# Two full attentions: outputs by channel in both, and a new order of ScalarE and VectorE

## The edit

The second attention takes the form of the first: pairs of one head and two query tiles, probabilities divided before the transposes, product by channel, gated by GpSimd (the last by VectorE). Its products use bank 6 alone, and bank 7 joins 4 and 5 for transposes. On even steps TensorE runs three groups of transposes, on odd steps one after the product. In both attentions the order of ScalarE's and VectorE's work within two steps is new; TensorE's order in the first is as before.

```diff
+                u["prob"] = a_probs[s % 3]
+                if "q_rest" not in more:
+                    u["product"] = ps[:, 6, 0:2 * P]
...
-                for st in range(ST):
-                    for h in range(HEADS):
+                for st, h, e in ((a, b, c) for a in range(0, ST, 2) for b in range(HEADS) for c in range(2)):
...
+            b["t_ring"] = itertools.cycle((4, 5, 7) if b["n"] else (4, 5))
+
+        def turned_in(b, s):
+            if b["n"] == 0:
+                return (1, s - 3), (0, s - 2)
+            return ((0, s - 2),) if s % 2 else ((1, s - 3), (0, s - 2), (1, s - 2))
...
 # TensorE
-                        if not later and paired(s - 4):
-                            pair = (s - 4) // 2
-                            pe.wait_ge(pair_emptied[l], pair + 1)
-                            for e, v in enumerate(pair_units(pair)):
-                                inc(pe.matmul(units[v]["o"], pair_out[:, pair % 2, e * P:(e + 1) * P],
-                                              fold[:, :], start=True, stop=True), pv_done[l])
...
+                        first_turned = [x for x in turned_in(b, s) if x != (0, s - 2) or s % 2 == 0]
+                        for part, x in first_turned:
+                            if begun(x):
+                                transposes_part(x, part)
+                        if paired(s - 4):
+                            u = units[s - 4]
+                            lag = 8 if b["n"] == 0 else 6
+                            if begun(s - lag):
+                                pe.wait_ge(o_freed_dve[l], units[s - lag]["o_count"])
...
+                        if s % 2 and begun(s - 2):
+                            transposes_part(s - 2, 0)
...
 # ScalarE, both attentions
-                            if later and begun(s - 2):
-                                x, c = s - 2, (s - 2) % U_MAX
-                                act.wait_ge(sums_set[l], x + 1)
-                                some = units[x]["prob"][:, 0:HALF]
-                                inc(act.activation(some, some, ACT.Copy, scale=rs[:, c:c + 1]), first_scaled[l])
                             if begun(s - 1):
                                 exps(s - 1, u0)
-                            if begun(s - 2 - later):
-                                high_part(s - 2 - later, 1)
...
+                            if s % 2:
+                                if begun(s - 2):
+                                    first_scale(s - 2)
+                                if begun(s - 3):
+                                    high_part(s - 3, 1)
+                                if begun(s - 1):
+                                    first_scale(s - 1)
+                                if begun(s - 4):
+                                    pair_half((s - 4) // 2)
+                            elif begun(s - 3):
+                                high_part(s - 3, 1)
+                            if begun(s - 2):
+                                high_part(s - 2, 0)
...
 # VectorE, first attention
+                            if begun(s):
+                                maxima(s, u0)
+                            if s % 2:
+                                if begun(s - 1):
+                                    sum_inverse(s - 1)
+                                if begun(s - 3):
+                                    rest_part(s - 3, 1)
+                                if begun(s - 6) and s != u1 + 5:
+                                    pair_added((s - 6) // 2)
+                            else:
+                                if begun(s - 3):
+                                    rest_part(s - 3, 1)
+                                if begun(s - 1):
+                                    sum_inverse(s - 1)
...
+                            if begun(s - 2):
+                                rest_part(s - 2, 0)
...
 # VectorE, second attention
                         if begun(s):
                             maxima(s, u0)
...
+                        if s % 2:
+                            if begun(s - 1):
+                                sum_inverse(s - 1)
+                            if begun(s - 3):
+                                rest_part(s - 3, 0)
+                                rest_part(s - 3, 1)
+                            if begun(s - 4):
+                                pair_added((s - 4) // 2)
+                            if begun(s - 2):
+                                rest_part(s - 2, 0)
+                        else:
+                            if begun(s - 3):
+                                rest_part(s - 3, 1)
+                            if begun(s - 1):
+                                sum_inverse(s - 1)
...
 # GpSimd: the loop of the first attention, now for both
+                    if t == branches[1]["merge_tiles"][1]:
+                        attention_rows(branches[1], iter(()))
```

More of the change, by code:

```diff
@@ L389, in build, with tgroup, t_bank @@
         t_counts = {"dve": 0, "act": 0}
-        def tgroup(who):
+        tbanks, tbank_before, tbank_used = [], [], {}
+        def tgroup(who, bank=None):
+            g = len(tgroups)
+            bank = 4 + g % 2 if bank is None else bank
             t_counts[who] += 1
             tgroups.append((who, t_counts[who]))
-            return len(tgroups) - 1
+            tbanks.append(bank)
+            tbank_before.append(tbank_used.get(bank))
+            tbank_used[bank] = g
+            return g
+        def t_bank(g):
+            return tbanks[g]
         def wait_tbank(eng, g, l):
-            if g >= 2:
-                who, n = tgroups[g - 2]
+            if tbank_before[g] is not None:
+                who, n = tgroups[tbank_before[g]]
                 eng.wait_ge((t_freed_dve if who == "dve" else t_freed_act)[l], n)
@@ L458, in build @@
                 u0 = len(units)
-                for st in range(ST):
-                    for h in range(HEADS):
[L461 to L464, removed]
+                for st, h, e in ((a, b, c) for a in range(0, ST, 2) for b in range(HEADS) for c in range(2)):
+                    kv = h // 2
+                    unit(bq_stack[:, h, (st + e) * P:(st + e + 1) * P], bk_stack[:, kv, 0, :], None,
+                         plain_chunks(lambda j: vb[j][:, kv, :]), "dve", st=st + e, head=h,
+                         k_rest=bk_stack[:, kv, 1, :])
                 b["passes"].append(dict(tiles=t, units=(u0, len(units))))
@@ L585, in paired @@
                 return u0 <= s < u1 and s % 2 == 1
-            def tiles_of(s):
-                count, more = divmod(s + 1 - u0, HEADS)
-                return range(count - 1, count) if begun(s) and more == 0 else range(0)
             for s in range(u0, u1 + 6):
-                yield s, begun, paired, tiles_of
-        LATER = (1, 0)
+                yield s, begun, paired
         def product_rows(pair):
@@ L611, in gated_last @@
             return units[2 * pair]["st"] == ST - 2
-        def plan_dense(b):
[L614 to L619, removed]
+        for b in branches[:2]:
+            b["t_ring"] = itertools.cycle((4, 5, 7) if b["n"] else (4, 5))
[3 more added lines that the diff above has]
+            return ((0, s - 2),) if s % 2 else ((1, s - 3), (0, s - 2), (1, s - 2))
+        def plan_dense(b):
+            for s, begun, paired in dense_steps(b):
+                for part, x in turned_in(b, s):
                     if begun(x):
-                        units[x]["groups"].append((tgroup("dve"), units[x]["chunks"][4 * part:4 * part + 4]))
-            return y
+                        units[x]["groups"].append((tgroup("dve", next(b["t_ring"])), units[x]["chunks"][4 * part:4 * part + 4]))
+            return []
         def rows_order(i):
@@ L994, in value_transposes @@
                     for i, wi in enumerate(idx):
-                        ins = pe.transpose(ps[0:rows, 4 + g % 2, i * P:(i + 1) * P],
+                        ins = pe.transpose(ps[0:rows, t_bank(g), i * P:(i + 1) * P],
                                            window_tokens(p["windows"][wi], STRIDES[p["g"]] if "g" in p else 1),
@@ L1440, in _ @@
                     pe.wait_ge(exp_done[l], b["passes"][-1]["units"][1])
-                    last_y = b["y"][-1] if n else units[u1 - 1]["groups"][-1][0]
+                    last_y = b["y"][-1] if n >= 2 else units[u1 - 1]["groups"][-1][0]
                     pe.wait_ge(t_freed_dve[l], tgroups[last_y][1])
@@ L1591, in exps @@
                         src = u["logits"]
-                        back = 3 if "q_rest" in u else 2
-                        if s - back >= u0:
-                            act.wait_ge(t_ready[l], units[s - back]["groups"][-1][0] + 1)
+                        if s - 3 >= u0:
+                            act.wait_ge(t_ready[l], units[s - 3]["groups"][-1][0] + 1)
                     else:
@@ L1651, in empty_values @@
                     empty_group(g, dst[0:rows, idx[0]:idx[0] + len(idx), :],
```

(52 more changed lines are left out.)

76 lines of the change are left out of this document (20 added, 56 removed).

## What the kernel has to compute

```python
def dense_attention(q, k, v):          # per block of queries
    logits = jnp.einsum("bqkgd,bskd->bkgqs", q_blk, k) * scale
    p = jax.nn.softmax(logits, axis=-1)
    return jnp.einsum("bkgqs,bskd->bqkgd", p, v)

for l in range(DEPTH):                 # DEPTH = 2
    ...
    y_a = dense_attention(q_a, k_a, v_a)    # branch 0
    y_b = dense_attention(q_b, k_b, b_v)    # branch 1
    ...
    y = concat([y_a, y_b, y_c, y_d]) * silu(gate_path)
    branch = einsum("bsnc,ncd->bsnd", y, w_branch[l])
    x = x + sum(gates * branch) @ w_out[l]
```

## Baseline

| | before |
|---|---|
| time, median of 3 | 2694.71 us (2693.75 to 2695.38) |
| the profiled execution | 2694.94 us |
| its span | 2693.1 us |
| PE busy | 2639.2 us (98%) |
| DVE busy | 1293.0 us (48%) |
| ACT busy | 1041.6 us (39%) |
| POOL busy | 893.0 us (33%) |
| chain that ended last | PE 90%, DVE 4%, ACT 4% |

### Its profile

How to read it: one execution, slowest core, us unless ns; L and a number is a source line. 1 busy time by engine, 2 the same in 40 slices (tenths; PEclk the granted TensorE clock), 3 DMA queues, 4 the chain that set the end, 5 groups by cost and what they waited for, 6 DMA issues and landing times.

```text
span 2693.1 us, 36416 instructions
## 1 busy us (share of the span) xinstructions
PE 2639.2 (98%) x13804; PEld 2213.6 (82%) x13804; DVE 1293.0 (48%) x2703; ACT 1041.6 (39%) x2142; POOL 893.0 (33%) x634
## 2 busy tenths in 40 slices
PE   9999999999999999999999999999999999999998
PEld 7788788878888878888887878788888888888887
DVE  5673467522444365533346735585234343555323
ACT  4583116511444525521226821174024445355111
POOL 3373420033433341223324624201333342322232
PEclk9999999999999999999999999999999999999999
DMA  6001110021111231111420011100211113211122
GB/s 195 16 9 36 51 36 20 1 63 47 43 47 43 69 91 40 40 40 57 145 68 13 4 47 40 46 11 10 61 45 46 48 43 95 65 40 30 50 103 93
DMA packets 201416, 138.04 MB, mean 51 GB/s; under 512 B 20968, under 2 KB 187496, under 8 KB 201208
## 3 DMA queue, kind: packets, MB, share of 16 engines
q1 hardware_dynamic: 186236, 129.14, 16.9%
q10 hardware_dynamic: 15008, 6.56, 0.9%
HBM read 120.77 MB, written 19.10 MB: 52 GB/s over the span
## 4 chain that ended last, share of the span: by engine, by line
PE 90%; DVE 4%; ACT 4%; issue 1%; POOL 0%; DMA 0%; ACTq 0%; POOLq 0%; DVEq 0%; SPq 0%
PE ps L974 25%; PE ps L937 10%; PE ps L939 10%; PE ps L938 10%; PE ps L1251 5%; PE ps L1178 4%; PE ps L1204 3%; PE ps L1040 3%; PE ps L1042 3%; PE ps L1041 3%; PE ps L1151 3%; PE ps L1152 2%; PE ps L1163 2%; ACT prob L1606 1%; PE ps L1495 1%
## 5 line engine op out<-in xcount | busy, mean ns | idle before, releaser
L2475 POOL CAST wh<-wraw 128x1024 fp32r<-128x1024 f32 (+3 forms) x148 | 167.3, 1130 | 1531.2 <-PE ps L939 758.0
L937 PE MATMUL ps<-xh,wh 128*128 128x512 f32 x1072 | 420.2, 392 | 2.2 <-ACT pt_split L1833 2.2
L939 PE MATMUL ps<-xh,wl 128*128 128x512 f32 x1072 | 417.4, 389 | 0.0
L938 PE MATMUL ps<-xl,wh 128*128 128x512 f32 x1072 | 417.1, 389 | 0.0
L2477 POOL TENSOR_TENSOR wl<-wraw,wh 128x1024 fp32r<-128x1024 f32 (+3 forms) x148 | 389.3, 2630 | 11.9
L974 PE MATMUL ps<-xh,wh 128*128 128x512 f32 x912 | 373.1, 409 | 2.6 <-DVE yl L2097 1.1
L974 PE MATMUL ps<-xh,wl 128*128 128x512 f32 x912 | 363.5, 399 | 0.0
L974 PE MATMUL ps<-xl,wh 128*128 128x512 f32 x912 | 362.7, 398 | 0.0
L1661 ACT ACTIVATE gs<-ps 128x512 f32<-128x512 f32 x96 | 57.0, 598 | 518.5 <-PE ps L939 515.2
L937 PEld LDWEIGHTS ps<-xh,wh 128*128 128x128 f32 x1072 | 201.3, 188 | 43.7 <-ACT pt_split L1833 3.0
L939 PEld LDWEIGHTS ps<-xh,wl 128*128 128x128 f32 x1072 | 201.2, 188 | 42.3
(11 more groups left out here) (315 smaller groups left out, 5217.8 us busy)
## 6 DMA issues: line engine op xcount, KB each, us to landing
wraw<-in_w_in_dram SPq DMA_DIRECT2D x128, 512.0 KB, 3.9
acc<-in_x_dram SPq DMA_DIRECT2D x16, 512.0 KB, 7.4
wraw<-in_w_branch_dram SPq DMA_DIRECT2D x64, 128.0 KB, 3.9
wraw<-in_w_out_dram SPq DMA_DIRECT2D x16, 512.0 KB, 3.5
dil_out<-cst ACTq DMA_DIRECT2D x96, 66.0 KB, 1.6
toep<-toep_row SPq DMA_DIRECT2D x16, 256.0 KB
xres<-acc SPq DMA_DIRECT2D x8, 512.0 KB, 2.6
acc<-xres SPq DMA_DIRECT2D x8, 512.0 KB, 7.9
```

The lines of the kernel that those rows point to most:

```text
L937: pe.matmul(dst, ah, bh, start=i == 0, stop=False)
L938: pe.matmul(dst, ah, bl, start=False, stop=False)
L939: last = pe.matmul(dst, al, bh, start=False, stop=i == len(ks) - 1)
L2475: inc(pool.tensor_copy(high, raw), w_hi[l])
```

## Expected

The prediction took TensorE to bound both full attentions, with ScalarE becoming tightest in the second. It summed 2694.7 - 10 (second attention's pairs) + 4 (its start) - 2 (first attention) = 2686.7 us, range 2678 to 2695.

## On the chip

Run time went down by 1.2%.

| | before | after |
|---|---|---|
| time, median | 2694.83 us (2693.75 to 2695.38) | 2663.02 us (2661.88 to 2663.56) |
| ratio, 95% interval | | 0.9881 [0.9867, 0.9896] |
| the profiled execution | 2694.94 us | 2663.23 us |
| its span | 2693.1 us | 2661.4 us |

The granted TensorE clock is 0.997 in both profiles, so it explains nothing here.

The account below looks back on a forecast made before the run.

Parts of the forecast that it names:

- TensorE bounds both attentions, nearly without a gap: Both full attentions: TensorE is busy nearly without a gap, so only work taken off it or a wait before it matters.
- little waits: First attention: TensorE's work is unchanged and a scaling fills ScalarE's 1.13 us idle before the product; 2 us gained, both layers.
- Taking off the folds and output transposes shortens the pair: Second attention: dropping folds (0.39 us) and output transposes (some 0.1 us a pair) leaves about 5.8 us of TensorE a pair.
- ScalarE becomes the tightest, at about 5.95 us a pair: Second attention: ScalarE's added scalings set 5.95 us a pair, a gain of 0.3 us; 10 us over both layers.
- The start of the second attention costs 4 us more: Start of the second attention: first transposes also wait for the inverse and a 1.56 us scaling; 2 us a layer, 4 us.
- The way to slower that was named: Second attention: even steps' transposes wait for scalings and banks, 6.5 us a pair instead of 6.26, about 2706 us; slower: 0.11.

## Review

### Why the direction was right and the size wrong

The main cause of the measured 31.8 us is the new order of ScalarE's and VectorE's work. In the first attention, where TensorE's products are the same, it gave 13.5 us. The second attention gave 17.3 us, and there the order decided whether the work taken off TensorE paid at all: with the second attention's new form but the old orders the kernel took 2701.8 us, 6.8 us more than before; the new orders in both attentions then brought it to 2671.7 us, 30.1 us less; the third transposes bank, with VectorE's order for it and GpSimd's earlier gating, brought the last 8.7 us, to 2663.0 us. The second attention needs both, form and order: the new orders with the old form were not run there, but by an estimate from the starts of the matmuls only about 0.4 us a pair was waiting, and 0.53 us was won.

That the kernel became faster, as forecast, does not bear out the forecast's reason: the form that takes work off TensorE made it slower by itself. Of the 24 us by which the forecast fell short, 11.5 us are the first attention, about 7 us the pairs of the second and about 3 us its start.

- **"TensorE bounds both attentions, nearly without a gap", so that "little waits" in the first: wrong, and the step that cost most.** The forecast counted 2 us for the first attention; it gave 13.5 us. The evidence was busy time and the idle marks of matmuls. In 78 us of that stage TensorE counted as busy for 76.61 us and ran 499 matmuls; after the change it ran 529 in the same stretch. A pair took 6.93 us and now takes 6.45 us with the same products. The forecast even used two emptyings of the product 7.03 us apart, and read from them only that ScalarE had 1.13 us to spare. It did not ask why the pair took that long.

- **The mechanism in the first attention.** In its order of work ScalarE stood in front of the product half until the product came, then did a bank, a scaling of 0.6 us and the exponential on which the next logits wait, and those logits lead to the next product: a loop of 6.82 us in a kernel with only VectorE's order new. Cutting the scaling of 0.61 us out would leave 6.2 us (an estimate from that loop), less than the 6.45 us a pair that was then reached. A second wait lay on VectorE: the sum of the halves stood in front of the rest that frees a transposes bank. In the kernel before it was mostly hidden behind the first; with only ScalarE's order new, TensorE's transposes on odd steps started 0.51 to 0.79 us after the logits instead of 0.23 us. With ScalarE's new order alone a pair still took 6.89 us, with VectorE's alone 6.84 us, with both 6.45 us. Neither order is the cause by itself.

- **"Taking off the folds and output transposes shortens the pair": wrong by itself.** With the form alone a pair of the second attention took 6.76 us instead of 6.43 us, because it inherited the first attention's loop through ScalarE (its logits waited for an exponential that came after the product half and a scaling); TensorE was then busy for 58.5 of 64 us and ScalarE for 55.0.

- **"ScalarE becomes the tightest, at about 5.95 us a pair": right.** The pair takes 5.90 us, and ScalarE is busy for 63.46 of 64 us. The gain was still mis-sized, 10 us forecast and 17.3 us measured. The pair before was taken as 6.26 us from one that happened to have no output transposes; the mean is 6.43 us. So a pair wins 0.53 us instead of 0.3, and 32 pairs make 17 us.

- **"The start of the second attention costs 4 us more": wrong.** In each layer the marked waits of TensorE before the first product add up to 2.9 us, against 2.4 us before, so about 0.5 us a layer was paid there and not 2 us. The first transposes wait for the scaling, but a step's logits now stand in front of them. 16 pairs at 0.53 us are 8.5 us a layer, and the stage became 8.7 and 8.6 us shorter.

- **The way to slower that was named (one product bank, banks freed late, a longer pair)** did not come about. The banks do matter: with two for the transposes and two for the products a pair takes 6.21 us instead of 5.90 us. With one product bank ScalarE stayed full, and no wait of TensorE for that bank shows between 420 and 490 us. Putting the third group of transposes back on the odd step changed nothing (2663.0 us).

Still open: the third bank, the order of VectorE that was made for it and GpSimd's earlier gating in the second attention were not run one without the other, so their shares of the 8.7 us are not known. In the first attention GpSimd's gating moved two steps later along with VectorE's sum of the halves; what that gives or costs beside the new orders was not run by itself either, so the 13.5 us hold it. With VectorE's old order alone 19.6 us were lost, 6.1 us more than both orders bring; about 3 us a layer of that fit GpSimd's gating, which had stayed at its later place (a wait of 2.86 us on TensorE shows it in each layer), but this was not run by itself.

### What to carry to other kernels

Judge a pipelined TensorE by the starts of the same instruction one round apart, and set that period beside the work of each engine; if no engine fills it, follow the loop (product, emptying, exponential, logits) and move out of it every operation that can run while its engine waits anyway. Where two engines each hold the round, mending one of them can show almost nothing in the period (here 6.93 us became 6.89 or 6.84 us with one, 6.45 us with both), so a small gain from one order does not mean that order was not a limit. Work taken off the busiest engine pays only if no such loop holds the round afterwards. Take the period as a mean over all kinds of rounds, not from one pair.

### What the runs showed of the hardware that was not expected

A matmul's row is longer than the distance to the next start: matmuls of 512 columns that follow one another start 0.23 us apart (192.01 after 191.78) and each is shown 0.39 to 0.40 us long. A wait shorter than that overlap of 0.16 us leaves no gap at all, and one of 0.37 us in front of the logits left no idle mark on the matmul, only 0.35 us on its weight load. ScalarE can be kept all but full, 63.46 of 64 us, beside a VectorE at 58.3 us, with three engines handing banks to one another.
